# Expert-selector weights formed on POOL instead of DVE, with two buffers for the sums and the GELU

## The diff under test

`share` and `w_sel` of group b move from DVE, where they stood behind the last dot product of the group, to POOL, behind the issue of the last up gather of group b+1 and ahead of the last four value gathers of group b. `dots` and `acts` get two buffers; `w_sel` had two already. DVE now waits for the GELU of two groups before, at the first dot product of a group; POOL's wait for the matmuls that read the `w_sel` buffer is for those of group b-2 where DVE waited for those of group b-1. The last group's weights are formed after all gathers are issued.

```diff
@@ -1755,7 +1755,7 @@
         self.xn, self.sums = sb("xn_tile", [P, D]), sb("sums", [P, D])
         self.resid, self.y_out, self.gfin = sb("resid", [P, D]), sb("y_out", [P, D]), sb("gfin", [P, D])
         self.dots, self.acts, self.share, self.stat = (
-            sb("dots", [P, TB]), sb("acts", [P, TB]), sb("share_w", [P, TB]), sb("y_stat", [P, 4]))
+            sb("dots", [P, 2, TB]), sb("acts", [P, 2, TB]), sb("share_w", [P, TB]), sb("y_stat", [P, 4]))
         self.w_sel = sb("w_sel", [P, 2, TB, BAND])
         self.xb, self.acc = s.ps("xb", [P, 2, D]), s.ps("y_acc", [P, D])
         self.u_landed = [sem(f"u_landed{i}") for i in range(U_SLOTS)]
@@ -1793,6 +1793,8 @@
                 nc.gpsimd.indirect_dma_start(
                     self.u_rows[:, n % U_SLOTS, :], None, a["expert_u"][0],
                     bass.IndirectOffsetOnAxis(ap=self.idx[:, n:n + 1], axis=0)).then_inc(self.u_landed[n % U_SLOTS], 16)
+            if t == TB - 1 and 0 <= b < NB - 1:
+                self.weigh(pool, b)
             if b >= 0 and t % GROUPS == GROUPS - 1:
                 first = TB * b + t - GROUPS + 1
                 if LENT <= first < LENT + U_SLOTS:
@@ -1806,6 +1808,19 @@
                     nc.gpsimd.indirect_dma_start(
                         rows, None, a["expert_v"][0],
                         bass.IndirectOffsetOnAxis(ap=self.idx[:, n:n + 1], axis=0)).then_inc(landed, 16)
+
+    def weigh(self, pool, b):
+        nc = self.nc
+        if b >= 2:
+            pool.wait_ge(self.v_free, TB * (b - 1))
+        if b:
+            pool.wait_ge(self.w_ready, b)
+        pool.wait_ge(self.gelu_done, b + 1)
+        nc.gpsimd.tensor_tensor(self.share[:], self.acts[:, b % 2], self.gate[:, TB * b:TB * (b + 1)],
+                                ALU.mult).then_inc(self.share_ready, 1)
+        pool.wait_ge(self.share_ready, b + 1)
+        nc.gpsimd.tensor_tensor(self.w_sel[:, b % 2], self.c.rep[:].unsqueeze(1).to_broadcast((P, TB, BAND)),
+                                self.share[:].unsqueeze(2).to_broadcast((P, TB, BAND)), ALU.mult).then_inc(self.w_ready, 1)
 
     def load_tile(self, sp, whole, into, landed, tile):
         lo, rows = tile * P, NS if tile == PT else P
@@ -1907,7 +1922,9 @@
                 self.root(act, b // QB - 1)
             if t == TB - 1 and b + 1 < NB:
                 act.wait_ge(self.dot_done, TB * (b + 2))
-                nc.scalar.activation(self.acts[:], self.dots[:], ACT.Gelu_apprx_tanh).then_inc(self.gelu_done, 1)
+                if b >= 1:
+                    act.wait_ge(self.share_ready, b)
+                nc.scalar.activation(self.acts[:, (b + 1) % 2], self.dots[:, (b + 1) % 2], ACT.Gelu_apprx_tanh).then_inc(self.gelu_done, 1)
 
     def take_sums(self, act, k):
         act.wait_ge(self.v_free, BAND * (k + 1))
@@ -1948,10 +1965,12 @@
                 n = TB * ub + t
                 if n % BAND == 0:
                     dve.wait_ge(self.xb_ready, n // BAND + 1)
+                if t == 0 and ub >= 2:
+                    dve.wait_ge(self.gelu_done, ub - 1)
                 dve.wait_ge(self.u_landed[n % U_SLOTS], 16 * (n // U_SLOTS + 1))
                 nc.vector.tensor_tensor_reduce(
                     out=self.u_rows[:, n % U_SLOTS, :], in0=self.u_rows[:, n % U_SLOTS, :], in1=self.xb[:, n // BAND % 2, :],
-                    scale=1.0, scalar=0.0, op0=ALU.mult, op1=ALU.add, accum_out=self.dots[:, t:t + 1]).then_inc(self.dot_done, 1)
+                    scale=1.0, scalar=0.0, op0=ALU.mult, op1=ALU.add, accum_out=self.dots[:, ub % 2, t:t + 1]).then_inc(self.dot_done, 1)
             at = TB * (b % QB) + t
             if b >= QB and at == 7:
                 self.add(dve, b // QB - 1)
@@ -1959,15 +1978,6 @@
                 self.mean(dve, b // QB - 1)
             if b >= QB and at == 11:
                 self.scale(dve, b // QB - 1)
-            if t == TB - 1 and ub < NB:
-                if b >= 1:
-                    dve.wait_ge(self.v_free, TB * b)
-                dve.wait_ge(self.gelu_done, ub + 1)
-                nc.vector.tensor_tensor(self.share[:], self.acts[:], self.gate[:, TB * ub:TB * (ub + 1)],
-                                        ALU.mult).then_inc(self.share_ready, 1)
-                dve.wait_ge(self.share_ready, ub + 1)
-                nc.vector.tensor_tensor(self.w_sel[:, ub % 2], self.c.rep[:].unsqueeze(1).to_broadcast((P, TB, BAND)),
-                                        self.share[:].unsqueeze(2).to_broadcast((P, TB, BAND)), ALU.mult).then_inc(self.w_ready, 1)
 
     def add(self, dve, tile):
         rows = NS if tile == PT else P
@@ -2432,6 +2442,7 @@
             @block.gpsimd
             def _(pool):
                 tok.pool_to(pool, STEPS)
+                tok.weigh(pool, NB - 1)
 
             @block.sync
             def _(sp):
```

## The program it belongs to

```python
eid = jnp.take_along_axis(cid, pos, axis=-1).reshape(C, PEER_HEADS * PEER_TOPK)   # 128 experts a token
g = jax.nn.softmax(top_s, axis=-1).reshape(C, PEER_HEADS * PEER_TOPK)
u = expert_u[eid]                                                                 # 128 rows of 1024 f32
act = jax.nn.gelu(jnp.einsum('cd,ced->ce', xc, u).astype(jnp.float32))
return jnp.einsum('ce,ced->cd', (g * act).astype(xc.dtype), expert_v[eid])        # 128 more rows
```

## The kernel as it stood

| what | value |
|---|---|
| time, median of 3 runs | 3372.57 us (3371.08 to 3372.59) |
| span of the profiled execution | 3370.6 us |
| busy: DVE, POOL, PE, ACT | 2152.6, 2070.8, 2039.1, 707.2 us |
| up gathers, busy and mean | x1056, 1017.8 us, 964 ns |
| value gathers into their own ring, busy and mean | x1048, 1015.1 us, 969 ns |
| DMA: queue of the gathers | 1107.43 MB |
| data rate, last 17 of 40 slices but the last | 396 to 421 GB/s |

### One profiled run, no edit

The page is one execution under the profiler, slowest core; times in us unless marked ns, Lnnn a source line. Parts: engine busy times, 40 slices in busy tenths (PEclk is TensorE's granted clock), DMA queues, the critical chain, the costliest instruction groups (busy, mean ns, idle before and its releaser), DMA issues.

```text
span 3370.6 us, 28708 instructions
## 1 busy us (share of the span) xinstructions
PE 2039.1 (60%) x8758; PEld 802.2 (24%) x8758; DVE 2152.6 (64%) x5536; ACT 707.2 (21%) x1341; POOL 2070.8 (61%) x2144
## 2 busy tenths in 40 slices
PE   5989466574888577645684656435643564355443
PEld 2444232231554133311231212101200121011000
DVE  5253788987576576623464968755875677568653
ACT  2361222222233244301220211101210121011001
POOL 0200377776667666733565777777777777777774
PEclk9989787786899777866697878656866777677656
DMA  3342599999999999999999999999999999999997
GB/s 113 123 171 81 220 383 391 395 373 404 397 419 419 415 418 378 375 393 369 412 403 421 419 406 419 419 420 420 419 416 420 419 413 415 420 419 409 410 419 296
DMA packets 347556, 1251.33 MB, mean 371 GB/s; under 512 B 43258, under 2 KB 49402, under 8 KB 343052
## 3 DMA queue, kind: packets, MB, share of 16 engines
q0 software_dynamic: 304128, 1107.43, 81.8%
q1 hardware_dynamic: 43276, 142.07, 11.2%
HBM read 1219.39 MB, written 29.96 MB: 371 GB/s over the span
## 4 chain that ended last, share of the span: by engine, by line
POOL 24%; DMA 19%; DVE 17%; PE 14%; issue 12%; ACT 3%; DVEq 0%; ACTq 0%; POOLq 0%
POOL v_rows L1806 13%; POOL u_rows L1793 11%; DMA u_rows<-expert_u,idx 8%; DMA v_rows<-expert_v,idx 8%; DVE u_rows L1952 7%; PE y_acc L1878 4%; PE pair L1562 2%; PE pair L2085 1%; PE pair L599 1%; DMA arena<-cache_kT 1%; DMA arena<-cache_v_old 1%; PE pair L1030 1%; PE pair L1009 1%; DVE arena L2213 1%; DVE arena L1115 1%
## 5 line engine op out<-in xcount | busy, mean ns | idle before, releaser
L1952 DVE CUSTOM_DVE_ANT_0 u_rows<-u_rows,xb 128x1024 f32<-128x1024 f32 x1056 | 1272.2, 1215 | 589.1 <-DMA u_rows<-expert_u,idx 575.2
L1793 POOL DMA_INDIRECT u_rows<-expert_u,idx x1056 | 1017.8, 964 | 670.6 <-issue 266.1
L1878 PE MATMUL y_acc<-v_rows,w_sel 128*32 128x512 f32 x4192 | 790.5, 888 | 917.0 <-DMA v_rows<-expert_v,idx 868.1
L1806 POOL DMA_INDIRECT v_rows<-expert_v,idx x1048 | 1015.1, 969 | 472.6 <-issue 309.3
L1878 PEld LDWEIGHTS y_acc<-v_rows,w_sel 128*32 128x32 f32 x4192 | 150.0, 140 | 1411.0 <-issue 865.5
L2085 PE MATMUL pair<-arena 128*128 128x512 f32 x576 | 284.0, 629 | 0.0
L1910 ACT ACTIVATE acts<-dots 128x8 f32<-128x8 f32 x132 | 27.4, 208 | 862.0 <-DVE dots L1952 861.4
L599 PE MATMUL pair<-arena 128*128 128x272 f32 (+1 forms) x576 | 151.4, 421 | 2.0 <-DVEq L770 1.8
L2085 PEld LDWEIGHTS pair<-arena 128*128 128x128 f32 x576 | 108.6, 202 | 174.3 <-issue 174.3
L2113 PE MATMUL pair<-arena,selx 128*128 128x64 f32 x264 | 56.2, 380 | 123.7 <-DVE arena L2235 94.9
L599 PEld LDWEIGHTS pair<-arena 128*128 128x128 f32 x576 | 109.4, 192 | 51.0 <-issue 29.8
(11 more groups left out here) (297 smaller groups left out, 2466.6 us busy)
## 6 DMA issues: line engine op xcount, KB each, us to landing
u_rows<-expert_u,idx POOLq DMA_INDIRECT x1056, 10.8
v_rows<-expert_v,idx POOLq DMA_INDIRECT x1048
arena<-w_in_tiles SPq DMA_DIRECT2D x32, 512.0 KB, 5.6
arena<-w_query_by_group SPq DMA_DIRECT2D x8, 2048.0 KB, 19.9
arena<-cache_kT SPq DMA_DIRECT2D x8, 1792.0 KB, 16.1
arena<-cache_v_near SPq DMA_DIRECT2D x8, 1024.0 KB, 11.0
arena<-x_prompt SPq DMA_DIRECT2D x12, 512.0 KB, 7.4
arena<-cache_v_old SPq DMA_DIRECT2D x8, 768.0 KB, 11.9
```

What stands on the lines that cost most here:

```text
L1793: nc.gpsimd.indirect_dma_start(self.u_rows[:, n % U_SLOTS, :], None, a["expert_u"][0], bass.IndirectOffsetOnAxis(ap=self.idx[:, n:n + 1], ...
L1806: nc.gpsimd.indirect_dma_start(rows, None, a["expert_v"][0], bass.IndirectOffsetOnAxis(ap=self.idx[:, n:n + 1], axis=0)).then_inc(landed, 16)
L1878: last = nc.tensor.matmul(self.acc[g * BAND:(g + 1) * BAND, half:half + HALF], self.w_sel[:, b % 2, n, :], self.value_slot(TB * b + n)[0][ ...
L1952: nc.vector.tensor_tensor_reduce(out=self.u_rows[:, n % U_SLOTS, :], in0=self.u_rows[:, n % U_SLOTS, :], in1=self.xb[:, n // BAND % 2, :], ...
```

## Expected

From about 1900 us POOL's issue of gathers was taken to bound the kernel. 66 us over 70 late groups less 20 absorbed, about +45, and -5 us before 1900 us gave 3412 us, range 3380 to 3450.

## Timing with the edit

Run time went up by 0.6%.

| | before | after |
|---|---|---|
| time, median (range) | 3374.11 us (3371.08 to 3387.94, 6 runs) | 3399.62 us (3391.32 to 3403.98, 6 runs) |
| ratio to before, 95% interval | | 1.006 (1.0045 to 1.0076) |
| span of the profiled execution | 3370.6 us | 3394.2 us |
| busy: DVE, POOL | 2152.6, 2070.8 us | 2077.4, 2176.9 us |
| up gather, issue to landing, median | 10.8 us | 6.9 us |

The change costs 0.6% by the ratio, and the interval does not hold 1 (the medians lie 25.5 us, 0.8%, apart). The timeline of the kernel after, 2900 to 2946 us, answers to the earlier trace rows; the columns are the same.

The account below looks back on a forecast made before the run.

Parts of the forecast that it names:

- +45 us late: After about 1900 us: 0.95 us a group on POOL over 70 groups, 66 us, less 20 us absorbed.
- -5 us early: Before 1900 us, some 62 groups: DVE loses stalls of up to 68 us, little on the path, against POOL's 0.95 us.
- The main cause: From about 1900 us POOL sets the pace, one gather every 1.25 us; the two operations add POOL's own time.
- TensorE would not wait for the weights: Late groups: TensorE needs the weights at 2922.86 us, POOL's operations stand before the value gather at 2916.73, so no wait.
- POOL would not wait for GELU: Late groups: GELU done at 2909.25 us, ahead of POOL's operations behind the up gather at 2915.43, so no wait.
- POOL's price a group: The two operations on POOL: 256 + 8 columns at 2.9 ns, 0.77 us, plus two fixed costs, 0.95 us.
- 20 us absorbed in POOL's late waits: 1900 to 3300 us: POOL's 39.6 us of waits for dot products and matmuls absorb 20 us of the 66.
- The way to the other side: Early stages: DVE's 68 us of stalls come back, half the late 42 us is absorbed: about 3325 us; faster 0.12.

## Review

### Why the prediction was right in its cause and high in its size

The forecast was 3412 us in a range of 3380 to 3450, slower with a chance of 0.81. The kernel measured 3399.62 us against 3374.11 before, ratio 1.006 (1.0045 to 1.0076): slower, inside the range, by 25.5 us where 39 were forecast. Its two terms, +45 us late and -5 us early, came out at +33.0 and -11.3 us in the profiled executions, both lower than forecast.

**The main cause, right.** The kernel is slower because the two multiplies stand in the line in which POOL issues gathers. After about 1900 us POOL issues one gather after another, 16 a group, and this sets the pace; the multiplies add 0.77 us to each of the last 71 groups, 54.7 us, and these groups took 33.0 us more in all (from the 61st group's GELU to the 132nd: 1447.8 us before, 1480.8 after). Three runs show that it is POOL's line. A further multiply, of which nothing reads the result, added 0.57 us a group to the line and 40.2 us over the 71 groups (0.57 x 71 = 40.5). With the multiplies back on DVE, behind the next dot product, the groups were back at the pace of before within 0.7 us. And when POOL did them two gathers earlier, so that none of TensorE's matmuls had to wait for the weights any more (275.6 us of such waits from 1900 to 3300 us in the changed kernel), the loss stayed (35.2 us). Nor does the backlog of transfers set the pitch of the gathers: it is 1.25 us before the change at the very first gathers, near 380 us, as in the late groups.

**TensorE would not wait for the weights: wrong, without effect on the time.** The prediction had the matmuls begin at 2922.86, 6 us behind the place where POOL would form the weights (2916.73). But they began so late because the value rows landed late, and that changed too: the median from issue to landing fell from 10.8 to 6.9 us for the up gathers (for value gathers the profile gives none), and TensorE did stand waiting for the weights, 44 times between 1900 and 3300 us. It was no loss: with the weights formed two gathers earlier it waited for the value gathers in their place (633.5 us, against 388.5 in the changed kernel), and POOL never waited for its matmuls there. That POOL would not wait for GELU was right for the late groups; before 1880 us it did, for 19.9 us in 3 waits.

**POOL's price a group, 0.95 us estimated, 0.77 measured.** The prediction took 2.9 ns a column from the nearest row, an operation of 1024 columns, and added two fixed costs (0.18 us) for which it had no row. The two multiplies took 0.21 us for 8 columns and 0.61 us for 256: from these two sizes alone about 1.6 ns a column and 0.2 us fixed for each. So the column was priced too high and the fixed cost too low, and it is luck that the sum came near the 0.82 us of the two. The price in the line is lower than the estimate because of the gap: between two gathers POOL lies idle for 0.30 us, and the first multiply starts 0.01 us behind a gather (2909.58 to 2909.59). Of the 1.07 us from the end of the up gather to the next value gather (2909.58 to 2910.65), 0.30 were there before. The Trainium skill, "GPSIMD Engine Reference", section "3.1 Elementwise — side-by-side cycle accounting", keeps elementwise work on DVE as its rule and has the two-input form about twice as slow on GpSimd (1.96 times for an add of 2048 elements); here the same 128x256 multiply took 425 ns on DVE and 640 on POOL on average (1.5 times), and the price that counted was not that ratio but the place in POOL's line.

**20 us absorbed in POOL's late waits: the size held, the reading did not.** The prediction took POOL's waits for dot products and matmuls, 27.4 and 12.2 us between 1900 and 3300 us, for slack, and half of them as usable. They were 94 waits, and 0.30 us of each is the plain gap ahead of a gather: 39.6 - 94 x 0.30 = 11.4 us of real waiting. After the change the waits for dot products come to 22.9 us in 75 times, 0.305 each, the gap and no more, and those for matmuls are gone. What the line absorbed can be added up from POOL's timeline between the 61st and the 132nd GELU. The gathers were busy 1085.5 us before and 1083.6 after; POOL was idle between two gathers for 362.3 us before and 321.1 after, 41.2 less; and the stretches with the multiplies, from the end of a gather to the start of the next, came to 76.1 us after: 76.1 - 41.2 - 1.9 = 33.0. Of the 41.2 us, 71 x 0.30 = 21.3 are gaps in whose place the multiplies stand. The other 19.9 and the 1.9 us are what was absorbed, and 15.6 of them were waits beyond the gap in 24 places before, of which none is left. What makes up the rest no run shows. That half of 39.6 us, most of which was plain gap, came out near this is luck.

**Before 1900 us: -5 us forecast, -11.3 measured, for another reason than the one given.** The prediction credited DVE's waits for GELU, spread evenly at 1.1 us a group (in the trace 106.1 of the 142.5 us lie before 1890 us). A kernel with the multiplies on DVE one dot product later cut these waits from 142.5 to 16.0 us, and its time was 0.9991 of before (0.9981 to 1.0001), no gain that can be measured: DVE waited 90.7 us more for up gathers in their place, and stood still no less than before. What counted was DVE's work. With the multiplies on POOL and two of the same sizes done on DVE for nothing, the lead of 11.3 us at 1880 us became a lag of 8.4 us. So 0.6 us less on DVE a group gave 19.7 us there in these executions (15.1 us over the whole program by the medians), and POOL's own two operations took about 9.8 us back. The lead was made in the first 19 groups (12.1 us at about 800 us) and stayed between 6 and 12 us from there to the 61st; with the idle operations on DVE it was 0.5 us at the 19th. Between 420 and 850 us DVE was busy 366 of 430 us before the change; it goes through dot products and the routing of the next tokens in one list there, and what leaves the list shortens it. This last is read from the order of the list and not tested apart. The gathers before the 61st GELU were also busy 6.9 us longer in all with the idle operations on DVE (950.4 against 943.5 us), and how much of the 19.7 us that is stays open.

**The way to the other side** asked for 68 us of DVE's early stalls to come back. They did not: with the wait for GELU taken away DVE stood waiting for other things in its place.

### What to carry to other kernels

Here the engine whose instructions follow each other with the same small gap for hundreds of microseconds was the pace-maker, with 0.94 us busy in each 1.25 and a share of 61% in the summary. Work moved onto it was paid for at the end, less what waiting it still had: 33.0 of 54.7 us for the first two multiplies, and 40.2 of 40.5 us for a further one, when nothing was left to absorb it. Before waits are counted as slack, subtract the gap that stands ahead of every instruction of that kind. And test an engine's standing still apart from its work: here taking away 126.5 us of one of DVE's waits gave nothing, since it waited for something else in its place, and taking 0.6 us of work a group gave 15 to 20 us, most of it in the stage where DVE was busy for 85% of the time.

### What the runs showed of the hardware that was not expected

Gathers on POOL follow each other at a pitch that differs by program: 1.25 us before and with the multiplies on DVE, 1.24 us in all four kernels with multiplies on POOL, and this already ahead of the first multiply. The timelines of POOL near 380 us, before and after:

```profile
379.94 0.94 POOL L1793 DMA_INDIRECT u_rows<-expert_u,idx  x1 [0.30 <-issue]
...
384.94 0.94 POOL L1793 DMA_INDIRECT u_rows<-expert_u,idx  x1 [0.30 <-issue]
```

```profile
380.28 0.94 POOL L1793 DMA_INDIRECT u_rows<-expert_u,idx  x1 [0.30 <-issue]
...
385.25 0.94 POOL L1793 DMA_INDIRECT u_rows<-expert_u,idx  x1 [0.30 <-issue]
```

Four intervals take 5.00 us before and 4.97 after. Over some 1130 late gathers that would be 8 us, but the gathers were busy 1085.5 and 1083.6 us in the late groups, since some took longer: the one behind the multiplies takes 0.98 or 0.99 us and not 0.94. No run here tells what sets the pitch; it stays open.

The time from issue to landing was no property of the transfer alone: 10.8 and 10.9 us (median of the up gathers) in the two kernels without multiplies on POOL, 6.7 to 7.1 us in the four with them, at nearly the same data rate: 406 to 420 GB/s before and 392 to 416 after, in the 16 slices of the span ahead of the last (the 396 to 421 in the table of the kernel before is not what these slices show). The busy share of the DMA engines in tenths, 40 slices, before and after:

```profile
DMA  3342599999999999999999999999999999999997
```

```profile
DMA  3342699999999999999999999999999999999997
```

They are busy for 90% or more in all but the first slices and the last, before and after. A reading that fits is that a pace-maker a few per cent slower lets their backlog shrink; it was not tested by itself. The Trainium skill, "Perfetto Trace Analysis", section "DMA Instruction — SWDGE (GPSIMD)", says that such an instruction's interval in the profile is the making of descriptors and not the movement of data; the trace agrees in that the instruction took 0.94 us and the landing 6.7 to 10.9 us, and what the 0.94 us are spent on no run here shows.
